# RG-LRU gates as two 64-row products side by side, tanh by half partitions, one half of tile 1 three steps later

**Profiler page.** How to read it: one execution, slowest core, us unless ns; L and a number is a source line. 1 busy time by engine, 2 the same in 40 slices (tenths; PEclk the granted TensorE clock), 3 DMA queues, 4 the chain that set the end, 5 groups by cost and what they waited for, 6 DMA issues and landing times. The chain is left out here.

```text
span 374.9 us, 4830 instructions; the slowest of 8 cores (370.8 to 374.9 us)
## 1 busy us (share of the span) xinstructions
PE 358.9 (96%) x1765; PEld 280.2 (75%) x1765; DVE 207.7 (55%) x380; ACT 193.5 (52%) x344; POOL 90.8 (24%) x90
## 2 busy tenths in 40 slices
PE   0999999999999999999999999999999999999995
PEld 0788887668866777777787888888888766667884
DVE  1743470555798954982543112432115779777876
ACT  3655852264837835745911012413417578666675
POOL 0000193832000074610000000267384000222520
PEclk9999999999999999999999999999999999999999
DMA  6989964401110122200510002633240995255941
GB/s 178 319 287 310 283 216 113 140 30 56 28 58 26 36 79 74 68 1 2 184 42 0 0 2 81 206 86 84 72 139 29 271 307 163 74 198 143 270 151 56
DMA packets 24390, 45.55 MB, mean 121 GB/s; under 512 B 2864, under 2 KB 3760, under 8 KB 24368
## 3 DMA queue, kind: packets, MB, share of 16 engines
q1 hardware_dynamic: 23664, 44.57, 39.3%
q10 hardware_dynamic: 704, 0.69, 0.6%
HBM read 44.65 MB, written 0.52 MB: 121 GB/s over the span
## 5 line engine op out<-in xcount | busy, mean ns | idle before, releaser
L480 POOL CAST own_h<-own_raw 128x512 fp32r<-128x512 f32 x40 | 29.2, 731 | 243.7 <-DMA own_raw<-in_w_own 188.8
L494 PE MATMUL pA<-main_h,xh 128*128 128x512 f32 x188 | 78.1, 416 | 1.0 <-DVE main_l L1316 0.8
L496 PE MATMUL pA<-main_h,xl 128*128 128x512 f32 x188 | 73.6, 392 | 0.0
L495 PE MATMUL pA<-main_l,xh 128*128 128x512 f32 x188 | 73.3, 390 | 0.0
L1316 DVE TENSOR_TENSOR main_l<-main_raw,main_h 128x512 fp32r<-128x512 f32 x82 | 57.2, 737 | 8.9 <-ACT main_h L955 8.5
L482 POOL TENSOR_TENSOR own_l<-own_raw,own_h 128x512 fp32r<-128x512 f32 x40 | 55.3, 1382 | 3.2
L955 ACT ACTIVATE main_h<-main_raw 128x512 fp32r<-128x512 f32 x82 | 47.3, 624 | 10.1 <-DMA main_raw<-in_w_all 9.9
L494 PEld LDWEIGHTS pA<-main_h,xh 128*128 128x128 f32 x188 | 35.3, 188 | 9.1 <-DVE main_l L1316 2.4
L496 PEld LDWEIGHTS pA<-main_h,xl 128*128 128x128 f32 x188 | 35.3, 188 | 7.8
L495 PEld LDWEIGHTS pA<-main_l,xh 128*128 128x128 f32 x188 | 35.4, 188 | 6.7 <-issue 0.7
L494 PE MATMUL pA<-xh,main_h 128*128 128x512 f32 x64 | 27.5, 430 | 0.0
(11 more groups left out here) (353 smaller groups left out, 692.9 us busy)
## 6 DMA issues: line engine op xcount, KB each, us to landing
main_raw<-in_w_all SPq DMA_DIRECT2D x40, 256.0 KB, 4.1
own_raw<-in_w_own SPq DMA_DIRECT2D x36, 256.0 KB, 2.7
main_raw<-in_w_out SPq DMA_DIRECT2D x24, 256.0 KB, 4.1
xraw<-in_xT SPq DMA_DIRECT2D x16, 256.0 KB, 8.3
xn<-in_x SPq DMA_DIRECT2D x8, 512.0 KB, 8.6
main_raw<-in_w_own SPq DMA_DIRECT2D x12, 256.0 KB, 5.1
late_raw<-in_w_gate SPq DMA_DIRECT2D x10, 256.0 KB, 6.3
main_raw<-in_w_gate SPq DMA_DIRECT2D x6, 256.0 KB, 7.9
```

The costliest lines, as they stand in the source:

```text
L480: g.tensor_copy(own_h[i][:, :], own_raw[i][:, :]).then_inc(s_oh, 1)
L494: mm(bank, st_h, mv_h, start=first, stop=False)
L495: mm(bank, st_h, mv_l, start=False, stop=False)
L496: return mm(bank, st_l, mv_h, start=False, stop=last)
```

**Old kernel.**

| | before |
|---|---|
| time, median of 3 runs (lowest, highest) | 381.69 us (379.61, 414.14) |
| profiled execution, own time | 376.78 us |
| its span, slowest core (all cores) | 374.9 us (370.8 to 374.9) |
| TensorE products busy | 358.9 us, 96% |
| VectorE busy | 207.7 us, 55% |
| ScalarE busy | 193.5 us, 52% |
| GpSimd busy | 90.8 us, 24% |
| gate products, L628: 32 records | 15.1 us, mean 595 ns |
| gate tanh, L1016: 16 | 11.0 us, 687 ns each |

**Task.**

```python
xc = causal_depthwise_conv4(xr) + conv_b            # (B, S, 512)
xb = xc.reshape(B, S, 8, 64)
r = sigmoid(einsum('bsnc,ncd->bsnd', xb, wa).reshape(B, S, 512) + ba)
i = sigmoid(einsum('bsnc,ncd->bsnd', xb, wx).reshape(B, S, 512) + bx)
log_a = -8.0 * r * softplus(-lam)
a = exp(log_a)
b = sqrt(-expm1(2.0 * log_a)) * (i * xc)
h = scan(a2 * h + b2)                               # along the sequence
```

**Modification.** Before, each gate had a weight matrix of 128 by 128 per tile with two blocks of 64 by 64 on its diagonal, and each gate's product took all 128 rows. Now one matrix of 128 by 128 per tile holds, in its upper 64 rows, the block of gate `a` and beside it that of gate `x`, and the same in its lower 64 rows with the two sides exchanged. The upper 64 rows write bank 0 of `pS`, the lower 64 rows write bank 1. Each bank then holds both gates of one 64-channel block, so each tanh works on 64 partitions, and for `ri` it reads one half of the partitions and writes the other. There are four tanh per tile half in place of two; the next half's products wait for all four. `rg_gates(1, 1)` goes from step 55 to 58, `gate_spread` from 58 to 60. The waits of the later consumers are renumbered to match.

```diff
-C_NG, C_PG, C_CW, C_CB, C_BA, C_BX, C_LAM, C_TINY, C_EPS, C_VP = 0, 8, 16, 32, 36, 40, 44, 48, 49, 50
-N_PRM = 58
+C_NG, C_PG, C_CW, C_CB, C_BA, C_BXA, C_BXB, C_LAM, C_TINY, C_EPS, C_VP = 0, 8, 16, 32, 36, 40, 44, 48, 52, 53, 54
+N_PRM = 62
...
-RD, RA = 12, 14
+RD, RA = 12, 18
+LO, HI = slice(0, P // 2), slice(P // 2, P)
...
-        wad = at("wad", [P, 2, RG_T, P], F32, RK + 28 * KB)
+        wad = at("wad", [P, RG_T, P], F32, RK + 28 * KB)
...
-                for gate in range(2):
-                    if h:
-                        pe.wait_ge(s_ra, RA * c + 1 + gate)
-                    elif c:
-                        pe.wait_ge(s_ra, RA * (c - 1) + 3 + gate)
-                    mm(pS[:, half(gate)], wad[:, gate, c, :], xc[c % 2][:, half(h)], start=True, stop=True).then_inc(s_rgp, 1)
+                if h:
+                    pe.wait_ge(s_ra, RA * c + 4)
+                elif c:
+                    pe.wait_ge(s_ra, RA * (c - 1) + 8)
+                for e, rows in enumerate((LO, HI)):
+                    mm(pS[:, half(e)], wad[rows, c, :], xc[c % 2][rows, half(h)], start=True, stop=True).then_inc(s_rgp, 1)
...
-                55: [lambda: rg_gates(1, 1)],
-                58: [lambda: gate_spread()],
+                58: [lambda: rg_gates(1, 1)],
+                60: [lambda: gate_spread()],
...
             def rg_sigmoids(c):
                 for h in range(2):
-                    for gate, (to, bias) in enumerate(((ra, C_BA), (ri, C_BX))):
-                        act.wait_ge(s_rgp, 4 * c + 2 * h + gate + 1)
-                        if c == 0 and h == 0 and gate == 0:
-                            act.wait_ge(s_pd, 2)
-                        if c and h == 0 and gate == 0:
-                            act.wait_ge(s_rd, RD * (c - 1) + 11)
-                        af(to[:, half(h)], pS[:, half(gate)], ACT.Tanh, bias=prm[:, bias + c:bias + c + 1], scale=0.5)\
-                            .then_inc(s_ra, 1)
+                    if c == 0 and h == 0:
+                        act.wait_ge(s_pd, 2)
+                    if c and h == 0:
+                        act.wait_ge(s_rd, RD * (c - 1) + 11)
+                    for n, (to, rows, e, at_rows, bias) in enumerate((
+                            (ra, LO, 0, LO, C_BA), (ra, HI, 1, HI, C_BA), (ri, LO, 0, HI, C_BXA), (ri, HI, 1, LO, C_BXB))):
+                        if n < 2:
+                            act.wait_ge(s_rgp, 4 * c + 2 * h + e + 1)
+                        af(to[rows, half(h)], pS[at_rows, half(e)], ACT.Tanh, bias=prm[at_rows, bias + c:bias + c + 1],
+                           scale=0.5).then_inc(s_ra, 1)
...
-                    dve.wait_ge(s_ra, RA * c + 1 + 2 * h)
+                    dve.wait_ge(s_ra, RA * c + 2 + 4 * h)
...
-                    dve.wait_ge(s_ra, RA * c + 2 + 2 * h)
+                    dve.wait_ge(s_ra, RA * c + 4 + 4 * h)
...
-    wad = np.zeros((P, 2, RG_T, P), f32)
-    for gate, blocks in enumerate((rg_wa, rg_wx)):
-        for n in range(8):
-            rows = slice(64 * (n % 2), 64 * (n % 2) + 64)
-            wad[rows, gate, n // 2, rows] = np.asarray(blocks)[0, n]
+    wad = np.zeros((P, RG_T, P), f32)
+    for n in range(8):
+        rows, other = [slice(64 * (i % 2), 64 * (i % 2) + 64) for i in (n, n + 1)]
+        wad[rows, n // 2, rows] = np.asarray(rg_wa)[0, n]
+        wad[rows, n // 2, other] = np.asarray(rg_wx)[0, n]
```

More of the change, by code:

```diff
@@ L455, in _ @@
             sp.wait_ge(s_xl, 2 * KD)
-            sp.dma_start(wad[:, :, :, :], io["wad"]).then_inc(l_wad, 16)
+            sp.dma_start(wad[:, :, :], io["wad"]).then_inc(l_wad, 16)
             for kind, n in order[RING - KD + OWN_RING:]:
@@ L692, in k_transposes @@
                 if b < 2:
-                    pe.wait_ge(s_ra, RA * (RG_T - 1) + 3 + b)
+                    pe.wait_ge(s_ra, RA * (RG_T - 1) + 7 + b)
                 else:
@@ L1025, in rg_decays @@
                 for h in range(2):
-                    act.wait_ge(s_ra, RA * c + 5 + h)
+                    act.wait_ge(s_ra, RA * c + 9 + h)
                     af(ra[:, half(h)], ra[:, half(h)], ACT.Exp, scale=pre[:, 28 + c:29 + c]).then_inc(s_ra, 1)
@@ L1032, in rg_logs @@
                     act.wait_ge(s_rd, RD * c + 2 + 2 * h)
-                    act.wait_ge(s_ra, RA * c + 5 + h)
+                    act.wait_ge(s_ra, RA * c + 9 + h)
                     af(ri[:, half(h)], zx[c % 3][:, half(h)], ACT.Ln, bias=prm[:, C_TINY:C_TINY + 1], scale=2.0)\
                         .then_inc(s_ra, 1)
-                    act.wait_ge(s_ra, RA * c + 9 + 2 * h)
+                    act.wait_ge(s_ra, RA * c + 13 + 2 * h)
                     af(zx[c % 3][:, half(h)], zx[c % 3][:, half(h)], ACT.Ln, bias=cst[:, 3, 0:1]).then_inc(s_ra, 1)
@@ L1339, in _ @@
                     small(v.tensor_scalar(t[1], t[0], 1.0, None, ALU.add))
-                    small(v.tensor_scalar(prm[:, C_BA:C_BA + 8], prm[:, C_BA:C_BA + 8], 0.5, None, ALU.mult))
+                    small(v.tensor_scalar(prm[:, C_BA:C_BA + 12], prm[:, C_BA:C_BA + 12], 0.5, None, ALU.mult))
                 if k == 4:
@@ L1397, in rg_starts @@
             def rg_starts(c):
-                dve.wait_ge(s_ra, RA * c + 8)
+                dve.wait_ge(s_ra, RA * c + 12)
                 starts = ra[:, :].rearrange("p (b t) -> p b t", t=P)[:, :, 0]
@@ L1403, in rg_quotients @@
                 for h in range(2):
-                    dve.wait_ge(s_ra, RA * c + 10 + 2 * h)
+                    dve.wait_ge(s_ra, RA * c + 14 + 2 * h)
                     v.tensor_tensor(ri[:, half(h)], ri[:, half(h)], zx[c % 3][:, half(h)], ALU.subtract).then_inc(s_rd, 1)
@@ L1409, in rg_scan @@
                 for h in range(2):
-                    dve.wait_ge(s_ra, RA * c + 13 + h)
+                    dve.wait_ge(s_ra, RA * c + 17 + h)
                     x_c = xc[c % 2][:, half(h)]
@@ L1762, in build_program @@
     shapes = {"xT": [D, S], "x": [NB, P, D], "gc": [P, N_GC], "pT": [PLE, P], "prm": [P, N_PRM], "cst": [P, 4, P],
-              "wad": [P, 2, RG_T, P], "w_gates": [P, KD, NG], "w_all": [len(ALL_GROUPS), D, HALF],
+              "wad": [P, RG_T, P], "w_gates": [P, KD, NG], "w_all": [len(ALL_GROUPS), D, HALF],
               "w_own": [len(OWN_GROUPS), D, HALF], "w_out": [12 * P, D], "w_gate": [D, D], "w_ple": [PLE, D]}
@@ L1796, in columns @@
         return np.asarray(a).reshape(-1, P).T
+    bx = columns(rg_bx)
+    twice = [np.concatenate([a, a]) for a in (bx[:64], bx[64:])]
     fixed = [columns(norm_g), columns(ple_norm_g), columns(np.asarray(rg_conv_w)[0]), columns(rg_conv_b), columns(rg_ba),
-             columns(rg_bx), columns(rg_lambda), np.full((P, 1), 2e-18, f32), np.full((P, 1), EPS, f32)]
-    wad = np.zeros((P, 2, RG_T, P), f32)
-    for gate, blocks in enumerate((rg_wa, rg_wx)):
-        for n in range(8):
-            rows = slice(64 * (n % 2), 64 * (n % 2) + 64)
-            wad[rows, gate, n // 2, rows] = np.asarray(blocks)[0, n]
+             *twice, columns(rg_lambda), np.full((P, 1), 2e-18, f32), np.full((P, 1), EPS, f32)]
+    wad = np.zeros((P, RG_T, P), f32)
[3 more added lines that the diff above has]
+        wad[rows, n // 2, other] = np.asarray(rg_wx)[0, n]
     i = np.arange(P)
```

**Predicted.** TensorE, busy 96% of the span, was taken as the bound; about 7 us of its work removed would nearly all return as waits at two places, net -0.9 us, giving 380.8 us, range 376.5 to 384.0.

**Outcome.** The kernel now needs 2.8% more time.

| | before | after |
|---|---|---|
| time, median (lowest, highest; runs) | 380.5 us (379.02, 414.14; 6) | 390.75 us (389.72, 392.13; 6) |
| ratio to before, 95% interval | | 1.0284 (1.0252 to 1.0316) |
| profiled execution, own time | 376.78 us | 390.68 us |
| span of all cores | 370.8 to 374.9 us | 381.3 to 388.8 us |
| granted clock, means of the cores | 0.997 to 1.000 | 0.969 to 0.991 |

What follows compares the result with a forecast made beforehand.

Steps and rivals of the forecast that it cites:

- prediction of no change: Whole kernel: predicted 380.8 us, a net of -0.9 us; chance of staying within 2% 0.90, slower by over 2% 0.04.
- eight groups of side-by-side products give back about 7 us: TensorE's gate products: a group takes 0.9 to 1.0 us instead of 1.88, so eight free about 7 us.
- tile 0's second half waits about 1.3 us: Tile 0, second half two steps (1.4 us) after the first: four tanh take 2.5 us, so TensorE waits about 1.3 us.
- tile 1's second half, three steps later, should find its data ready: Tile 1's second-half gate products do not wait; their first tanh starts at about 114.3 instead of 114.08.
- ScalarE's tanh, 0.69 us each at half partitions, some 0.6 us apart: ScalarE's gates: half the partitions take the same 0.69 us, so 16 tanh become 32, 10 us more.
- both chains, of tile 1 to phase 2 and of tile 3 to phase 3, hand all savings back: Longer ScalarE chains delay the low weight part and VectorE's keys; nearly all 7 us saved return as TensorE waits.
- the start of phase 3 was forecast to move by -1 to +1 us: TensorE's wait for VectorE's keys, at 185.44 before, moves by -1 to +1 us; no TensorE work is removed after it.

**Why the prediction of no change was wrong.**

**The cause of the outcome.** The change put new waits on an engine that was full: on core 3 TensorE waited 11.0 us between its first gate product and the start of phase 3, where it had waited 1.6 us. At the lower clock that followed the long waits about 5.0 us more went. The cheaper products gave back 3.7 us. With 9.4 us of added waits, 9.4 + 5.0 - 3.7 = 10.7 us, which is what the stretch grew by. The same sum, made from core 3's waits and clock, comes within 1.0 us of the stretch in each of six other kernels with parts of the change. Those six ran on a second chip, the changed kernel only on the first. Three parts of the change make the waits, each shown by a run:

- The place of one job. With the gate products of tile 1's second half, `rg_gates(1, 1)`, moved from step 55 to 58 (and the small job `gate_spread` from 58 to 60) in the kernel before, it took 381.89 us against 377.16 (ratio 1.0127). This is the largest part that a run shows by itself.
- The doubled tanh. With each tanh of 128 partitions alone split in two of 64 the kernel before took 382.12 us against 378.08 (1.0078). With whole tanh in the changed kernel, which leaves out the exchange of the gates' halves, the ratio was 1.0125 where that of the changed kernel is 1.0284.
- The order of two waits ahead of the first tanh of a tile. Put back in the changed kernel, the ratio was 1.0210, and TensorE's wait in tile 0 fell from 2.73 to 1.39 us.

The side-by-side products alone, with the place, the written order of the waits and the whole tanh of before, and again without the exchange of the halves, gave 377.7 us against 378.08 (0.9980, 0.9956 to 1.0003).

**Step: eight groups of side-by-side products give back about 7 us. Mis-sized; 3.7 us.** I set 0.9 to 1.0 us, half of what eight records of the scores take, against 1.88 us for a group before. Both were off. The 1.88 us is a row whose end is modelled, and the new group stands alone among 128-row products. TensorE, core 3, before the change, around one group:

```profile
106.50 0.39 PE L496 MATMUL pA<-xh,main_l 128*128 128x512 f32 x1
106.73 1.88 PE L628 MATMUL pS<-xc,wad 128*128 128x512 f32 x4
108.04 0.79 PE L494 MATMUL pA<-xh,main_h 128*128 128x512 f32 x1
108.67 0.40 PE L495 MATMUL pA<-xl,main_h 128*128 128x512 f32 x1
```

and after:

```profile
105.57 0.39 PE L497 MATMUL pA<-xh,main_l 128*128 128x512 f32 x1
105.89 1.13 PE L629 MATMUL pS<-xc,wad 64*128 64x512 f32 x4
106.94 0.50 PE L495 MATMUL pA<-xh,main_h 128*128 128x512 f32 x1
107.28 0.39 PE L496 MATMUL pA<-xl,main_h 128*128 128x512 f32 x1
```

From the product ahead of the group to the second one behind it there are 2.17 us before and 1.71 us after; without the group there would be 0.46. So the group costs 1.71 and 1.25 us, and the gain is 0.46 us, 3.7 for eight. Each side of a 64-row group adds some 0.1 us: the starts lie 0.32 and 0.34 us apart where 0.23 is usual. The Trainium skill (TensorEngine Tiling (Array Packing), Key Properties) says that changing the tiling mode drains TensorE; the two longer distances agree with it. Between them the group's two pairs of records fill 1.05 us (105.89 to 106.94), where pairs in the middle of the scores start 0.43 us apart, core 3 before:

```profile
300.66 0.59 PE L714 MATMUL pS<-keys,qT 64*128 64x512 f32 x1
...
301.09 0.59 PE L714 MATMUL pS<-keys,qT 64*128 64x512 f32 x1
```

**Step: tile 0's second half waits about 1.3 us. Too small; 2.7 us.** Half of it was the load of the tanh table. Before, it ran ahead of the wait for the products; the change swapped the two waits, and the load of 1.28 us came behind. With the order put back the wait was 1.39 us, near what I had said. The Trainium skill (ScalarE: Activation LUTs, What ACT_TABLE_LOAD costs) gives 1283 ns for a load, and the trace agrees with 1.28 us. I read the swap in the diff as a mere rewriting.

**Step: tile 1's second half, three steps later, should find its data ready. This is the step that failed.** Its own data were ready. But TensorE's step 56, which now comes ahead of it, needs a bank that VectorE frees with `rg_input(5)`, and the move does not make VectorE earlier. The row of VectorE, core 3, before:

```profile
114.58 0.68 DVE L1375 TENSOR_TENSOR zx<-pA,rstd_row 128x512 f32<-128x512 f32 x1
```

It ended at 115.27, 37.6 us behind the first gate product, and step 56 began at 115.44, TensorE, core 3, before:

```profile
112.91 1.98 PE L628 MATMUL pS<-xc,wad 128*128 128x512 f32 x4 [0.85 <-DVE xc L1384]
...
115.44 0.39 PE L494 MATMUL pA<-xh,main_h 128*128 128x512 f32 x1
```

The gate products and their wait of 0.85 us lay in front and filled time in which step 56 could not have run. Behind step 56 they filled nothing. With the place alone changed TensorE waited 2.57 us, again until 37.7 us behind the first gate product (3.03 us in the whole change), and tile 1's second tanh, at the head of a chain with hardly a gap, began late: the gate products stood 39.2 us behind tile 0's first ones in place of 35.3. In the whole change the first tanh of that half, which I had put 0.2 us later, came at 118.67, 45.3 us behind the first gate product in place of 36.4. I had looked for what the moved job waits for, and not for what the jobs that it lets pass wait for.

**Step: ScalarE's tanh, 0.69 us each at half partitions, some 0.6 us apart. Half right.** The duration was right (684 ns). Two whole tanh begin 0.59 us apart, four halves 0.70 us apart, so four take 2.8 us where I said 2.5. The next products wait for all four; at tile 0, step 20, that is the other half of the wait.

**Step: both chains, of tile 1 to phase 2 and of tile 3 to phase 3, hand all savings back. Borne out for the products alone** (ratio 0.9980; the stretch became 1.2 us shorter). That kernel had whole tanh; none was run with the new products and the doubled tanh but without the new place and order, the two parts that the forecast took to be free. But for the whole change the start of phase 3 was forecast to move by -1 to +1 us, and it moved by 10.7.

**What was not in the sum: the clock.** Before, the granted clock was 1.00 through the stretch. After, on core 3, it fell behind each of the three waits of 2.7 to 3.0 us, starts went from 0.23 to 0.42 us apart, and 5.0 us were lost; over the eight cores it was 1.7 to 6.8 us. With the place alone the longest wait was 2.6 us; the clock fell behind it on six cores, the slowest among them, which cost 1.7 us each, and held on two, core 3 being one. With the tanh alone or the products alone no wait in the stretch was over 1.4 us, and the clock stayed at 1.00 in it on all cores. The ratios of place, tanh and products alone add up to 1.85% (1.27 + 0.78 - 0.20) where the whole change costs 2.84%. The order of the waits, which none of these three is written with, and the clock behind the further long waits can make up the rest, and so can the difference between the chips: on the first, cores 6 and 7 already ran at a mean clock of 0.92 from 10 to 70 us, ahead of the changed instructions. How it divides between them was not separated. The Trainium skill (TensorE: Matmul & The Clock Gate, What's actually happening) says that the throttled state is the default and activity lifts it; the rows agree in so far as the low clock follows the waits.

**What to carry to other kernels.**

When a job is moved in an in-order queue, check the waits of the jobs that it lets pass: a job in front of a wait can cost nothing, where the same job behind it costs all of itself and delays what hangs on it. On ScalarE a tile cut into half partitions costs twice the time, so cutting one pays only where what it buys is on the path. On an engine at 96% new waits can cost more than their length, as the clock can fall behind the long ones (here behind waits of 2.6 to 3.0 us). That differs from core to core, so read all of them: with the place alone core 3 lost nothing to the clock, and six of the eight cores lost 1.7 us.

**What the runs showed of the hardware.**

- A group of side-by-side products (four 64-row records) among 128-row products costs 1.25 us against 1.71 us for 128 rows, about 0.1 us of it on each side.
- The tanh of 64 x 512 takes 684 ns, that of 128 x 512 687 ns; back to back they begin 0.70 and 0.59 us apart.
- The load of a table goes behind whichever wait the instruction stream gives it. With the waits for the products first and the parameters second it began 0.02 us after the work ahead of it; with the two swapped, 1.82 us after. In the kernel with the products alone, written in the first way, the compiled stream gave the load both waits, and it began 1.81 us after.
- Behind waits of 2.6 to 3.0 us TensorE's products of 512 columns began 0.42 us apart instead of 0.23 for some microseconds. Not each time: with the place put back the clock fell behind the same wait of 2.73 us on five cores and held on three, and with the place alone it fell behind 2.56 to 2.58 us on six cores and held on two.
